# A mixture-of-experts layer: the shared expert cut into even and odd columns, and the first gather moved behind the slot matrix

## The diff under test

The shared expert's 256 hidden columns are laid out as 128 even and 128 odd ones, 1 MB of w1 and w3 each. The even ones are multiplied in the routing stretch, as before but half as wide; the odd ones are loaded into the same half of room 4 once the second batch's first products are done, and multiplied beside the two small batches 2 and 3, one half of the tokens each, from tokens that the gather's product turns along with an identity (`next_sh`). Expert 5's other half is loaded into room 4 early. The rooms of later batches and their loads are renumbered. The first gather needs the slot matrix alone, which is made straight from `pos`, and the first up product follows its slices one by one (`k % 2`). Listing the experts comes behind it. The remainder `rest` is made in place of `hs`. The scaling of `hs` goes from VectorE to ScalarE, and the root and the group mask take fewer VectorE operations.

```diff
-AT13 = ((0, 1, 2, 3), (6, 4, 5, 0), (1, 2, 3, 6), (4, 5, 0, 1), (2, 3),
...
+AT13 = ((0, 1, 2, 3), (6, 4, 5, 0), (1, 2, 3, 6), (5, 0, 1, 2), (3, 6),
...
+SHARED_AT, SHARED_BESIDE = 4, (2, 3)
...
-N_WARM = 18
+N_WARM = 15
...
-        rest = reg_d[:, 0:2048].rearrange("p (a k m) -> p a k m", a=2, k=KT)
+        rest = hs
...
-            sp.dma_start(sh13, I["s_w13"].rearrange("p (k n) -> p k n", k=KT)).then_inc(S["sh_in"], 16)
+            sp.dma_start(sh_room, I["s_w13"][0]).then_inc(S["sh_in"], 16)
+            sp.dma_start(room13[4][:, 2048:4096], w13v[EB + 1, :, 2048:4096]).then_inc(S["pair_in"], 16)
...
-            sp.wait_ge(S["sh_part"], 1)
-            sp.dma_start(room13[4][:, 0:2048], w13v[EB + 1, :, 0:2048]).then_inc(S["pair_in"], 16)
-            sp.wait_ge(S["sh_part"], 2)
-            sp.dma_start(room13[4][:, 2048:3072], w13v[EB + 1, :, 2048:3072]).then_inc(S["pair_in"], 16)
             sp.wait_ge(S["sh_up"], 2)
-            sp.dma_start(room13[4][:, 3072:4096], w13v[EB + 1, :, 3072:4096]).then_inc(w13_in[4], 16)
-            sp.wait_ge(S["rest_ready"], 1)
-            sp.wait_ge(S["gath_done"], 4)
-            sp.dma_start(room13[5][:, 2048:4096], w13v[EB + 2, :, 2048:4096]).then_inc(w13_in[5], 16)
+            sp.dma_start(room13[4][:, 0:2048], w13v[EB + 1, :, 0:2048]).then_inc(w13_in[4], 16)
             sp.wait_ge(S["up_part"], 1)
             sp.dma_start(room13[0][:, 0:2048], w13v[EB + 3, :, 0:2048]).then_inc(S["part_in"], 16)
+            sp.wait_ge(S["gath_done"], 4)
+            sp.wait_ge(S["parts_ready"], 1)
+            sp.dma_start(room13[5][:, 2048:4096], w13v[EB + 2, :, 2048:4096]).then_inc(w13_in[5], 16)
...
             sp.wait_ge(S["up_done"], 3)
             load13(6, e3)
+            sp.dma_start(sh_room, I["s_w13"][1]).then_inc(S["sh_in"], 16)
 
             f0, f1, f2, f3 = listed(SMALL_AT + EB)
-            load13(4, f0)
             sp.wait_ge(S["up_done"], 4)
-            load13(5, f1)
-            load13(0, f2)
+            load13(5, f0)
+            load13(0, f1)
...
+            sp.wait_ge(S["sh_up"], 4)
+            load13(4, e3)
...
-            def shared_up(a, ks):
+            def shared_even(a, ks):
                 for k in ks:
-                    last = mm(ps[a][:, :], hT[:, k, 128 * a:128 * a + 128], sh13[:, k, :], k == 0, k == KT - 1)
+                    last = mm(ps[2 + a][:, 0:F], hT[:, k, 128 * a:128 * a + 128], sh13[:, k, :], k == 0, k == KT - 1)
...
+            shared_even(0, range(0, 2))
+            turn_h(1)
...
             router_logits(0)
-            turn_h(1)
-            pe.wait_ge(S["sh_in"], 32)
-            shared_up(0, range(0, 2))
             router_logits(1)
-            shared_up(1, range(0, 2))
-            shared_up(0, range(2, 4))
-            shared_up(1, range(2, 4))
-            shared_up(0, range(4, 6))
+            shared_even(0, range(2, KT))
+            shared_even(1, range(KT))
...
-            shared_up(1, range(4, 6))
-            shared_up(0, range(6, 7))
...
-            shared_up(0, range(7, KT))
-            shared_up(1, range(6, KT))
...
+                    if sh is not None:
+                        pe.wait_ge(S["masks_ready"], 4)
+                        for w in range(3):
+                            mm(ps[6 + n % 2][:, 256 * (k % 2) + 128:256 * (k % 2) + 256], parts[w][:, sh, k, :], ident_b,
+                               w == 0, w == 2)
...
-            pe.wait_ge(S["pgT_evac"], 1)
             gather_first(0)
...
+            def shared_up(a, ks):
+
+                if a == 0:
+                    pe.wait_ge(S["sh_in"], 48)
+                else:
+                    pe.wait_ge(S["sh_actT"], 3)
+                for k in ks:
+                    last = mm(ps[1][:, 0:F], xTg[:, k, 128:256], sh13[:, k, :], k == 0, k == KT - 1)
...
                 for k in range(KT):
+                    if before is None and p == 0 and k % 2 == 0:
+                        pe.wait_ge(S["xd" if k % 4 else "xa"], k // 4 + 1)
...
+            def first_batch():
+
+                pe.wait_ge(S["pgT_evac"], 1)
+                up(0, 0, None, "plain")
+                turn_even(0)
+                turn_even(1)
+                list_items()
+                turn_slots(0, "plain")
+                up(0, 1, None, "plain")
...
-            place(0, 0)
+            for a in range(2):
+                last = tt(P0[:, a], iota.unsqueeze(1).to_broadcast([128, EB, SLOTS]),
+                          pos[:, a, 0:EB].unsqueeze(2).to_broadcast([128, EB, SLOTS]), ALU.is_equal)
+            last.then_inc(S["P_ready"], 1)
```

More of the change, by code:

```diff
@@ L186, in build @@
                  for i in range(3)]
-        rest = reg_d[:, 0:2048].rearrange("p (a k m) -> p a k m", a=2, k=KT)
+        rest = hs
         Pm = rx(EB * SLOTS).bitcast(BF16).rearrange("p (a e s) -> p a e s", a=2, e=EB)
         PG = rx(2 * EB * SLOTS).rearrange("p (a e s) -> p a e s", a=2, e=EB)
+        silu_s = [reg_d[:, 256 * a:256 * a + 128] for a in range(2)]
+        act_s = [reg_d[:, 256 * a + 128:256 * a + 256] for a in range(2)]
         PT = reg_d[:, 2048:2304].rearrange("p (a t) -> p a t", a=2)
@@ L242, in build @@
         eq_c = rt(2 * NG * NG).rearrange("p (a i j) -> p a i j", a=2, i=NG)
-        rk1, gmask = two(rt(2 * NG)), two(rt(2 * NG))
+        rk1, lim = two(rt(2 * NG)), two(rt(2 * NG))
         top8 = two(rt(16))
@@ L257, in build @@
         ssqk = sm(32)
+        ident_b = small[:, taken["small"] - 64:taken["small"]].bitcast(BF16)
         eps_col, neg_half_eps, three_halves = sm(1), sm(1), sm(1)
@@ L307, in build, with beside @@
         last2_in = [sem(f"last2_in{n}") for n in range(len(LAST_COLUMNS))]
+        def beside(it):
+            return SHARED_BESIDE.index(it) if it in SHARED_BESIDE else None
         def chunked(ap):
@@ L375, in load_end @@
                 sp.wait_ge(S["up_done"], N_FIRST * NPAIR)
-                load13(3, one[0])
-                load13(6, one[1])
-                load13(4, one[2])
+                for i in range(3):
+                    load13(END13[0][i], one[i])
                 sp.wait_ge(S["up_done"], plain * NPAIR + 1)
-                load13(5, one[3])
+                load13(END13[0][3], one[3])
                 sp.wait_ge(S["down_done"], N_FIRST * 2)
@@ L383, in load_end @@
                 load2(5, one[1])
-                load13(0, two[0])
+                load13(END13[1][0], two[0])
                 sp.wait_ge(S["down_done"], plain * 2 + 2)
@@ L398, in load_end @@
                 piece13(3, 0, 4, S["last13_in"])
[L399 to L402, removed]
+                for i in (2, 3):
+                    piece13(i, 4, 6, S["last13_third_in"])
+                for i in (2, 3):
+                    piece13(i, 6, KT, w13_in[END13[1][i]])
                 def piece2(s, e, n):
@@ L484, in _ @@
             load2(1, f1)
-            sp.wait_ge(S["up_done"], 5)
-            load13(1, f3)
+            sp.wait_ge(S["up_done"], 6)
+            load13(1, f2)
+            load13(2, f3)
+            wides = listed(0, 2)
+            load13(3, wides[0])
+            load13(6, wides[1])
             sp.wait_ge(S["down_done"], 6)
@@ L525, in _ @@
             load2(5, e1)
+            sp.wait_ge(S["up_done"], 12)
+            load13(4, e3)
+            load13(5, wides[2])
+            load13(0, wides[3])
             sp.wait_ge(S["down_done"], 12)
@@ L928, in project_attention, with turn_y @@
                     if a == 0 and hf == 0:
+                        turn_y()
                         sums_of_squares(sqa, 2, 1)
-            project_attention(0)
[L933 to L938, removed]
+            def turn_y():
+                pe.wait_ge(S["y5_gelu"], 2)
+                for a in range(2):
+                    for q in range(4):
+                        j = 2 * q + a
+                        last = nc.tensor.transpose(ps[a][:, 128 * q:128 * q + 128], ygel[:, 128 * j:128 * j + 128], ident[:, :])
+                    last.then_inc(S["yT_done"], 1)
+            project_attention(0)
             pe.wait_ge(S["glu_in"], 16)
@@ L1072, in _, with shared_turn @@
             gather_first(3)
-            for a in range(2):
-                pe.wait_ge(S["sh_act"], a + 1)
-                av = act_o[a].rearrange("p (m j) -> p j m", j=2)
-                for j in range(2):
-                    last = nc.tensor.transpose(ps[2 + a][:, 128 * j:128 * j + 128], av[:, j, :], ident[:, :])
-                last.then_inc(S["sh_T"], 1)
+            def shared_up(a, ks):
[5 more added lines that the diff above has]
+                    last = mm(ps[1][:, 0:F], xTg[:, k, 128:256], sh13[:, k, :], k == 0, k == KT - 1)
+                if k == KT - 1:
+                    last.then_inc(S["sh_up"], 1)
+            def shared_turn(a):
+                pe.wait_ge(S["sh_act"], a + 3)
+                nc.tensor.transpose(ps[1][:, 0:128], act_o[1][:, 0:128], ident[:, :]).then_inc(S["sh_T"], 1)
             def up(it, p, before, kind, loads=None):
@@ L1091, in up @@
```

(182 more changed lines are left out.)

174 lines of the change are left out of this document (84 added, 90 removed).

## The program it belongs to

```python
h = h + mixed @ w_out[l]              # a state-space mixer and an attention, joined
hn = rms_norm(h, g_ffn[l])            # 256 tokens of 1024
scores = sigmoid(hn @ w_router)       # 64 experts in 8 groups
sel = where(expert_mask > 0, scores + router_bias, -inf)   # the best 4 groups
_, idx = top_k(sel, 8)
gate = 2.5 * w / sum(w)               # of the 8 chosen experts
routed = sum over e of gate[:, e] * ((silu(hn @ e_w1[e]) * (hn @ e_w3[e])) @ e_w2[e])   # 256 hidden columns each
shared = (silu(hn @ s_w1) * (hn @ s_w3)) @ s_w2                                         # 256 hidden columns
return h + routed + shared
```

## Baseline

| what | before |
|---|---|
| median of the timed runs | 607.42 us |
| profiled execution, time / span | 609.04 / 607.3 us |
| TensorE matmul busy | 574.7 us (95%) |
| VectorE / ScalarE busy | 241.3 (40%) / 144.9 us (24%) |
| moved by DMA, mean rate | 224.98 MB, 370 GB/s |
| chain that ended last | PE 63%, DMA 30%, SPq 3%, DVE 2% |
| loads issued in the routing stretch, at | 143.73, 148.20, 152.18, 159.21, 160.77, 164.20 us |
| next refills of up rooms / down rooms, at | 168.43, 173.68 / 169.43, 184.15 us |

### Profiler output for the unedited kernel

The page is one execution under the profiler, slowest core; times in us unless marked ns, Lnnn a source line. Parts: engine busy times, 40 slices in busy tenths (PEclk is TensorE's granted clock), DMA queues, the critical chain, the costliest instruction groups (busy, mean ns, idle before and its releaser), DMA issues.

```text
span 607.3 us, 9914 instructions
## 1 busy us (share of the span) xinstructions
PE 574.7 (95%) x3936; PEld 265.3 (44%) x3936; DVE 241.3 (40%) x637; ACT 144.9 (24%) x315; POOL 18.5 (3%) x65
## 2 busy tenths in 40 slices
PE   9999999999999998999789998999999989999686
PEld 6455565555543443443333442434343424343322
DVE  5999753468733143133413241313232223223122
ACT  6953763133320210210110120212120202010101
POOL 4001230000000000000000000000000000000000
PEclk9999999999999999999979999999999999999898
DMA  8963567994599999999999999999999999999994
GB/s 319 429 264 131 64 229 296 422 365 149 191 383 423 427 425 411 424 424 426 424 427 426 421 429 421 427 423 430 417 430 420 429 421 426 423 430 424 421 405 146
DMA packets 30110, 224.98 MB, mean 370 GB/s; under 512 B 6752, under 2 KB 7264, under 8 KB 12896
## 3 DMA queue, kind: packets, MB, share of 16 engines
q1 hardware_dynamic: 29344, 223.17, 90.0%
q10 hardware_dynamic: 720, 1.18, 0.6%
HBM read 222.11 MB, written 1.05 MB: 367 GB/s over the span
## 4 chain that ended last, share of the span: by engine, by line
PE 63%; DMA 30%; SPq 3%; DVE 2%; issue 1%; ACT 0%; DVEq 0%
PE bank L733 61%; DMA ring<-in_e_w 14%; DMA wreg<-in_e_w 11%; DMA reg_ab<-in_e_w 4%; SPq L360 1%; SPq L419 1%; PE bank L1130 1%; SPq L357 0%; DVE wreg L1522 0%; PE bank L780 0%; PE bank L1157 0%; PE bank L968 0%; PE bank L828 0%; DVE wreg L1806 0%; DVE reg_ab L1525 0%
## 5 line engine op out<-in xcount | busy, mean ns | idle before, releaser
L733 PE MATMUL bank<-ring,wreg 128*32 128x512 f32 (+2 forms) x1256 | 243.8, 604 | 8.6 <-DMA wreg<-in_e_w 6.0
L733 PE MATMUL bank<-wreg 128*32 128x512 f32 (+5 forms) x437 | 146.1, 598 | 5.6 <-DMA wreg<-in_e_w 3.2
L733 PEld LDWEIGHTS bank<-ring,wreg 128*32 128x32 f32 (+1 forms) x1256 | 69.7, 119 | 113.9 <-issue 111.9
L1522 DVE TENSOR_TENSOR wreg<-wreg,bank 128x256 f32<-128x256 f32 x27 | 11.4, 421 | 175.8 <-ACT wreg L1449 175.8
L733 PE MATMUL bank<-wreg,reg_ab 128*128 128x512 f32 (+1 forms) x192 | 75.4, 543 | 0.0
L733 PE MATMUL bank<-reg_ab,wreg 128*64 128x512 f32 (+2 forms) x192 | 70.8, 559 | 3.8 <-DMA ring<-in_e_w 2.9
L733 PE MATMUL bank<-reg_d 128*128 128x512 f32 (+1 forms) x140 | 63.5, 592 | 2.9 <-DVE reg_d L1955 2.9
L733 PE MATMUL bank<-side,wreg 128*32 128x512 f32 (+2 forms) x142 | 57.1, 601 | 4.7 <-DMA ring<-in_e_w 4.7
L1265 ACT ACTIVATE reg_d<-bank 128x512 f32<-128x512 f32 (+2 forms) x46 | 21.6, 469 | 163.2 <-PE bank L733 99.7
L1522 DVE TENSOR_TENSOR acc<-acc,bank 128x512 f32<-128x512 f32 (+1 forms) x70 | 47.0, 672 | 31.0 <-PE bank L733 29.9
L733 PEld LDWEIGHTS bank<-wreg 128*32 128x32 f32 (+4 forms) x437 | 39.9, 124 | 41.5 <-issue 40.4
(11 more groups left out here) (206 smaller groups left out, 389.5 us busy)
## 6 DMA issues: line engine op xcount, KB each, us to landing
ring<-in_e_w SPq DMA_DIRECT2D x36, 2048.0 KB, 24.6
ring<-in_e_w SPq DMA_DIRECT2D x46, 1024.0 KB, 21.0
wreg<-in_e_w SPq DMA_DIRECT2D x14, 2048.0 KB, 22.7
reg_ab<-in_e_w SPq DMA_DIRECT2D x8, 2048.0 KB, 26.4
wreg<-in_e_w SPq DMA_DIRECT2D x12, 1024.0 KB, 19.7
side<-in_e_w SPq DMA_DIRECT2D x9, 1024.0 KB, 19.7
wreg<-in_w_in SPq DMA_DIRECT2D x2, 2048.0 KB, 25.3
wreg<-in_w_out SPq DMA_DIRECT2D x1, 4096.0 KB, 12.8
```

The source lines that it names most:

```text
L733: return nc.tensor.matmul(out_, lhsT, rhs, start=start, stop=stop, **kw)
L1522: return nc.vector.tensor_tensor(out_, a, b, op)
```

## Expected

The prediction took the kernel to be bound by its weight stream where the change acts. It summed 607.4 - 5.5 (earlier restart less later bytes) + 2 (clock and room 4, 1 us each) = 603.9 us, range 600.5 to 608.0.

## Timing with the edit

Run time went down by 0.54%.

The changed kernel took 604.43 us (median of 5 runs, 603.76 to 605.65) beside 608.84 us (607.25 to 609.18, 5 runs) of the kernel before: the ratio is 0.9946, 95% interval 0.992 to 0.9972, or 3.3 us less with 1.7 to 4.9 us in the interval.

A forecast was written before the change was run, and what follows sets the result against it.

The forecast's parts named there:

- the stream bounds the kernel and that the restart is what counts: Weight stream: full at about 427 GB/s from 175 us; gain is the earlier restart less bytes not loaded in the gap.
- the first up product starts near 149 us and the second refill near 166 us: Routing stretch: first up product some 8 us earlier than 157.08 us; second refill near 166 us, before at 173.68 us.
- about a microsecond: Routing chain on VectorE: claimed to lose about a microsecond.
- the up product runs along with the gather's evacuation: After the first gather: first up product overlaps the gather's evacuation, part of its start some 8 us earlier.
- loading 1 MB less in the routing stretch costs 2.5 us: Odd shared columns, loaded later instead of in the gap: 1.05 MB at 427 GB/s, 2.5 us against the gain.
- 5.5 us of lead: Weight stream: what about 8 us of earlier restart leaves after 2.5 us for the odd columns' later load.
- TensorE, idle for some 3 us ahead of the mask, has its clock brought down and loses 1 us: Routing stretch with the filler gone: clock falls to the 1.2 GHz level for some microseconds; 1 us taken off.
- room 4, held by the odd columns, costs another 1 us: Two small batches: room 4 is held, loads are issued later where the queue is thin; 1 us taken off.
- about 7 us more of TensorE work fit beside the small batches: Odd products and their gather, about 7 us of TensorE, fit beside batches that wait for weights.
- The strongest way to the other side: Two rare batches, one room fewer, 7 us more TensorE work: queue dry twice, clock falls, about 610 us; slower 0.15.

## Afterwards

### Why the prediction came out as it did

The time was forecast as 603.9 us from a base of 607.4 us, 3.5 us less, and the kernel got 3.3 us faster by the ratio. The main cause: the stream of weights, which sets the end from 160 us on, restarts earlier. The refill behind the second up product was issued at 166.32 instead of 173.68 us, 7.36 us earlier, and the largest step towards that is that the first gather no longer stands behind shared products on TensorE: from the first product on the mask of chosen experts to the gather it took 2.42 instead of 6.46 us, 4.04 us less. With products of 7.3 us put back between the mask and the gather, and nothing else changed, the refill came 5.06 us later and the kernel took 5.3 us more, 1.0033 of the kernel before.

That step has a price which takes back about as much as it gives. The 1.05 MB of odd columns, loaded later, are 2.5 us at 425 GB/s, and the room plan that goes with them costs 1.7 us: 4.2 us against 4.04 us. So what is left of the gain is about the size of the other steps, above all the earlier turn of the mixer's output: with that alone undone the kernel took 1.9 us more than the changed one. This is a sum of steps; no run kept the whole shared expert in the routing stretch beside the other changes, so whether moving the odd half gains anything by itself stays open.

- That the stream bounds the kernel and that the restart is what counts: right. From 235 to 550 us both kernels load at 425 GB/s, and the lead of 1.2 MB that the changed one has at 235 us it still has at 550 us. The chain that ended last names TensorE for 76% of the span; but with the odd columns' work left out and their load kept, TensorE was busy 5.6 us less (569.6 against 575.2 us) and the time was the same (0.9944 against 0.9946).
- That the first up product starts near 149 us and the second refill near 166 us: right in size (149.35 and 166.32 us), but not all of it for the reason given, and so in part luck. Of the 7.73 us by which the up product starts earlier, 1.73 were won before the routing stretch: the mixer's output is turned earlier, so that TensorE no longer waits 0.94 us for its copies, and three warm-up products are gone. The forecast had no such term; with that part alone undone the kernel took 0.9978 instead of 0.9946 of the kernel before, and the up product started 1.52 us later. Another 0.59 us lie between there and the router's scores, and what won them is not shown. The chain on VectorE from the scores to the first product on the mask lost 1.06 us (138.59 to 145.53 us before, 136.27 to 142.15 us after), the "about a microsecond" that was forecast.
- That the up product runs along with the gather's evacuation: this step gave little. From the gather to the up product it took only 0.31 us less, because TensorE's queue has a small product that counts the tokens beyond the experts' slots ahead of the up product, and that waited 0.42 us for VectorE's ranking, to 149.13 us.
- That loading 1 MB less in the routing stretch costs 2.5 us: the trace fits it, no run tried it alone. The refill is 7.36 us earlier, and the lead of the stream at 195 us is 0.8 + 1.1 MB, 4.5 us at 425 GB/s; 2.9 us are missing. The forecast had 5.5 us of lead.
- That TensorE, idle for some 3 us ahead of the mask, has its clock brought down and loses 1 us: this step failed. The even products ended at about 142.3 us, just as the mask came (its first product starts at 142.15 us); TensorE idled 1.10 us in the whole slice from 140 to 145 us, behind the mask and not ahead of it, and the granted clock was 1.00 in it and in the following ones. The Trainium skill, "TensorE: Matmul & The Clock Gate", section "What's actually happening", has the clock at one of two levels, 1.2 or 2.4 GHz, set by how busy TensorE was. The trace agrees: 1.00 here, and 0.65 in the mean from 308 to 312 us, behind a slice of 4 us in which TensorE was busy for 0.03 us and waited for weights.
- That room 4, held by the odd columns, costs another 1 us: right in kind, too small. The stream lost 0.7 MB, 1.7 us, between 195 and 235 us (402 against 420 GB/s). With the odd columns' work left out and their load kept, the loss was the same (401 GB/s); with neither odd columns nor the new room plan it was gone (418 GB/s).
- That about 7 us more of TensorE work fit beside the small batches: right. Leaving that work out, with the load kept, took 5.6 us off TensorE's busy time and bought nothing that can be measured.
- The strongest way to the other side, a DMA queue that runs dry twice for about 4 us and a clock that falls, giving about 610 us: it came only in part. The worst slice of 4 us, 208 to 212 us, still moved 309 GB/s at a DMA share of 0.85, and the clock stayed at 1.00 from 195 to 235 us.

So the sum of 3.5 us came near partly by luck, as misses in part cancel: the lead was 1 us smaller and the price of the room 0.7 us larger than forecast, 1.7 us together, and against that the clock took nothing instead of 1 us. Measured in the trace the sum is 4.5 - 1.7 = 2.8 us, inside the interval of the timed runs.

### What to carry to other kernels

Where a stream of weights sets the end, look for the place where the stream stands still, and follow back what frees the first room; work that only fills a wait on one engine must be short enough to be over when the wait ends, or what stands over is paid for. Work moved from there into a stage that waits for weights cost nothing here on the engine, but its bytes and its room did: 2.5 us for 1.05 MB that no longer came while the stream stood still, and 1.7 us for the room plan, seen as a dip in GB/s and not as a busy engine. Set that price against what the move wins, here 4.04 us, before moving anything. Count the lead in bytes by slices of both traces; it shows where a gain is won and where it is given back.

### What was not expected of the hardware

A product of 128 tokens with 256 fp32 columns comes as two instructions: eight of them took 3.7 us, about 0.46 us each, twice what was taken for them when the products that were put back between mask and gather were sized. The shared products of the kernel before run at the same rate: six instructions with 512 columns took 2.84 us, 0.47 us each, against 0.23 us for one with 256. And a single room shows at once: with six rooms instead of seven for two batches, with the 1 MB in place of 2 MB and the order of loads that go with it, the stream fell from 420 to 402 GB/s while TensorE had no more idle time to show for it (39.02 of 40 us busy, 38.53 before).
